# The gate's w_ada halves: one a block from block 17 to 80, in place of two a block from 58 to 89

## The edit

The gate's 64 halves are spread over blocks 17 to 80, one a block, always behind the block's second big product. Each half writes a PSUM column of its own with start and stop in its own group; VectorE adds the two columns and the bias in two operations once block 81 is reached. GpSimd issues the load of the next half at the end of a block's list, behind the four quarters of weights, in place of two places inside the list. The buffer stays the same one.

```diff
--- before.py
+++ after.py
@@ -13,6 +13,7 @@
 CONV_A = 3
 CONV_B = 31
 HALO = 32
+GATE_SPAN = 64
 H = 512
 T = 2 * H
 HH = HALO // 2
@@ -428,10 +429,11 @@
         def shift_upto(b):
             return KC + min(KC, KC * (b + 1) // CA)
 
-        gate_from = NWIN + 2
-        gate_upto = lambda b: 2 * KC + max(0, min(KC, (b + 1 - gate_from)))
-        gate_done = gate_from + KC - 1
-        assert gate_done < 2 * NWIN
+        gate_from = CA + 1
+        gate_at = {gate_from + i * GATE_SPAN // NA: 2 * NA + i for i in range(NA)}
+        assert len(gate_at) == NA
+        gate_done = max(gate_at)
+        assert gate_done < 2 * NWIN - 2
 
         def ada_buf(m):
 
@@ -441,10 +443,7 @@
 
         def ada_units(b):
             lo = shift_upto(b - 1) if b > 0 else KC
-            hi = shift_upto(b)
-            if b >= gate_from:
-                lo, hi = gate_upto(b - 1), gate_upto(b)
-            return range(2 * lo, 2 * hi)
+            return range(2 * lo, 2 * shift_upto(b))
 
         def program_pe(e):
             def ones(rhs, out, width=H):
@@ -455,16 +454,19 @@
                 buf, d_half, count = ada_buf(m)
                 e.wait_ge(d_half, count)
                 out = psS[:, 128 + u:129 + u]
+                start, stop = f == 0, f == 1
                 if m < NA:
                     out = ps_scale(u // 2)[:, u:u + 1]
                     if m % 4 == 0 and m >= 32:
                         e.wait_ge(v_g, 2 * (m // 4 - 7) if m < 48 else m // 4 - 3)
                 elif m >= 2 * NA:
+                    out = psS[:, 128 + m - NA:129 + m - NA]
+                    start, stop = True, True
                     e.wait_ge(a_sm, issued[0])
                 for k in range(KP):
                     ins = e.matmul(out, lhsT=buf[:, k * 128:(k + 1) * 128],
-                                   rhs=cact_b[:, f * KP + k:f * KP + k + 1], start=(f == 0 and k == 0),
-                                   stop=(f == 1 and k == KP - 1))
+                                   rhs=cact_b[:, f * KP + k:f * KP + k + 1], start=(start and k == 0),
+                                   stop=(stop and k == KP - 1))
                 ins.then_inc(p_ada, 1)
 
             def smallp(b):
@@ -549,6 +551,8 @@
                     ones(sq[:], psO)
                 for m in halves[:len(halves) // 2]:
                     ada(m)
+                if b in gate_at:
+                    ada(gate_at[b])
 
                 e.wait_ge(a_y0, b + 1)
                 e.wait_ge(v_t2, b + 1)
@@ -1306,8 +1310,15 @@
                 if b == gate_done + 1:
                     e.wait_ge(p_ada, 3 * NA)
                     e.wait_ge(p_small, len([b2 for b2 in small if b2 <= b]))
-                    e.tensor_tensor(out=gate[:], in0=psS[:, 128 + 2 * KC:128 + 3 * KC], in1=cn["b_gate"][:],
-                                    op=ALU.add).then_inc(v_gate, 1)
+                    for f in range(2):
+                        if f == 1:
+                            after()
+                        ins = e.tensor_tensor(out=gate[:], in0=psS[:, 128 + NA + f:128 + 2 * NA:2],
+                                              in1=(gate, cn["b_gate"])[f == 0][:], op=ALU.add)
+                        if f == 0:
+                            step(ins)
+                        else:
+                            ins.then_inc(v_gate, 1)
                 if b == HF + 2:
                     e.wait_ge(a_ln, 1)
                     e.reciprocal(out=hs, in_=hs).then_inc(v_hf, 1)
@@ -1432,8 +1443,6 @@
             ada_upto(NA + 5)
             for b in range(NB):
                 halves = ada_units(b)
-                if b >= gate_from and len(halves):
-                    ada_upto(halves[-1] + 1)
                 if b + 1 in phase_start[1:4]:
                     e.wait_ge(d_tr[3], 16 * (phase[b] + 1))
                 for i in (3, 1, 2, 0):
@@ -1441,12 +1450,12 @@
                         quarter(b + 2, i)
                     if i == 1 and b < CA:
                         ada_upto(min(halves[len(halves) // 2 - 1] + 6, 2 * NA))
-                    if i == 2 and b >= gate_from and len(halves):
-                        ada_upto(min(halves[-1] + 2, 3 * NA))
                 if b < CA:
                     ada_upto(min(halves[-1] + 6, 2 * NA))
                 if b == gate_from - 1:
                     ada_upto(2 * NA + 1)
+                if b in gate_at and gate_at[b] + 1 < 3 * NA:
+                    ada_upto(gate_at[b] + 2)
 
         def program_sp(e):
             def store_block(b):
```

## What the kernel has to compute

```python
def reference(x, c, norm_g, w_ada, b_ada, w_in, ...):
    c_act = jax.nn.silu(c)                       # (4, 4096)
    mod = c_act @ w_ada[l] + b_ada[l]            # w_ada: 4096 x 12288, f32
    shift, scale, gate = jnp.split(mod, 3, axis=-1)
    h = _rmsnorm(x, norm_g[l]) * (1.0 + scale[:, None, :]) + shift[:, None, :]
    proj = jnp.einsum("bsd,de->bse", h, w_in[l])         # 4096 x 14336
    ...                                          # two convolutional mixers make y_a, y_b
    y = jnp.concatenate([y_a, y_b], axis=-1)
    x = x + gate[:, None, :] * jnp.einsum("bse,ed->bsd", y, w_out[l])
    return _rmsnorm(x, final_g)
```

## Baseline

| | before |
|---|---|
| time, median of 3 runs | 4312.23 us |
| the profiled execution's own time | 4306.89 us |
| its span (slowest core) | 4305.3 us |
| spans of the 8 cores | 4274.5 to 4305.3 us |
| TensorE matmul busy | 3744.5 us (87%) |
| VectorE busy | 3033.4 us (70%) |
| GpSimd's DMA queue q0 | 402.70 MB, 58.2% of the 16 DMA engines |
| `aq` from `w_ada`, all 90 issues | 512 KB each, median 9.9 us from issue to landing |

### Profiler output for the unedited kernel

How to read it: one execution, slowest core, us unless ns; L and a number is a source line. 1 busy time by engine, 2 the same in 40 slices (tenths; PEclk the granted TensorE clock), 3 DMA queues, 4 the chain that set the end, 5 groups by cost and what they waited for, 6 DMA issues and landing times.

```text
span 4305.3 us, 66708 instructions; the slowest of 8 cores (4274.5 to 4305.3 us)
## 1 busy us (share of the span) xinstructions
PE 3744.5 (87%) x22818; PEld 1767.4 (41%) x22818; DVE 3033.4 (70%) x4106; ACT 826.4 (19%) x1237; POOL 405.9 (9%) x772
## 2 busy tenths in 40 slices
PE   0119999999999999999999999999999989888881
PEld 0014444444444444444444444444444434333330
DVE  1462222389999999888888788898998666555455
ACT  1201110122221111111221222222221222211110
POOL 1011111000000000011111111100000000000000
PEclk9959999999999999999999999999999999999995
DMA  9799999877767878769899999877777999999998
GB/s 188 159 168 174 183 182 185 157 157 158 153 129 148 175 171 172 165 130 169 161 175 170 169 178 173 161 151 152 146 133 175 196 223 226 234 209 235 234 233 292
DMA packets 298396, 769.40 MB, mean 179 GB/s; under 512 B 34768, under 2 KB 84048, under 8 KB 298064
## 3 DMA queue, kind: packets, MB, share of 16 engines
q0 software_dynamic: 110592, 402.70, 58.2%
q1 hardware_dynamic: 162704, 337.27, 25.9%
q10 hardware_dynamic: 24768, 25.17, 1.9%
HBM read 1011.72 MB, written 155.98 MB: 271 GB/s over the span
## 4 chain that ended last, share of the span: by engine, by line
PE 55%; DMA 27%; DVE 7%; issue 4%; SPq 4%; POOL 0%; ACT 0%; DVEq 0%; ACTq 0%; POOLq 0%
PE psY L494 29%; PE psZ L494 14%; DMA aq<-w_ada 9%; PE psX L494 9%; DMA yu<-w_ada 5%; DMA ub<-xT 4%; SPq L1617 3%; DMA zt_d<-ob 3%; DMA outT<-yu 2%; PE psS L484 2%; DMA ops<-pl_d 1%; DMA ob<-xT 1%; DVE ops L857 1%; PE psS L465 1%; DMA zr_d<-ob 1%
## 5 line engine op out<-in xcount | busy, mean ns | idle before, releaser
L494 PE MATMUL psY<-ops,wq 128*128 128x512 bf16 x6912 | 1542.2, 379 | 22.9 <-ACT ytmp L792 9.8
L494 PEld LDWEIGHTS psY<-ops,wq 128*128 128x128 bf16 x6912 | 675.5, 98 | 846.3 <-issue 38.3
L892 DVE SCALAR_TENSOR_TENSOR acc<-ub,c_wB,acc 128x512 f32<-128x512 f32 (+1 forms) x928 | 630.7, 746 | 0.0
L494 PE MATMUL psY<-ops,tt 128*128 128x512 bf16 x2304 | 549.1, 394 | 74.1 <-ACT ob L742 74.0
L494 PE MATMUL psZ<-ops,tt 128*128 128x512 bf16 x2304 | 527.0, 382 | 20.2 <-DVE ops L1374 20.2
L494 PE MATMUL psX<-ops,wq 128*128 128x512 bf16 x2304 | 537.6, 388 | 0.0
L494 PE MATMUL psZ<-ops,wq 128*128 128x512 bf16 x2304 | 521.2, 379 | 1.3 <-DVE ops L1287 1.3
L1413 POOL DMA_DIRECT2D wq<-w_in x448 | 236.7, 529 | 2384.4 <-PE psZ L494 1145.3
L494 PEld LDWEIGHTS psY<-ops,tt 128*128 128x128 bf16 x2304 | 227.5, 101 | 360.3 <-issue 120.1
L494 PEld LDWEIGHTS psZ<-ops,tt 128*128 128x128 bf16 x2304 | 226.7, 99 | 298.5 <-issue 31.8
L494 PEld LDWEIGHTS psZ<-ops,wq 128*128 128x128 bf16 x2304 | 225.1, 98 | 274.9 <-issue 4.7
(11 more groups left out here) (174 smaller groups left out, 2640.3 us busy)
## 6 DMA issues: line engine op xcount, KB each, us to landing
wq<-w_in POOLq DMA_DIRECT2D x448, 512.0 KB, 7.9
wq<-w_out POOLq DMA_DIRECT2D x128, 512.0 KB, 11.4
yu<-w_ada POOLq DMA_DIRECT2D x102, 512.0 KB, 18.6
aq<-w_ada POOLq DMA_DIRECT2D x90, 512.0 KB, 9.9
yu<-xT SPq DMA_DIRECT2D x64, 512.0 KB, 9.2
raw_d<-ob SPq DMA_DIRECT2D x25, 1024.0 KB, 20.3
ops<-pl_d ACTq DMA_DIRECT2D x12, 2048.0 KB, 17.7
yu<-raw_d SPq DMA_DIRECT2D x84, 256.0 KB, 5.9
```

The costliest lines, as they stand in the source:

```text
L494: ins = e.matmul(out[:, 0:H], lhsT=weights[j], rhs=op(j, r), start=(start and j == 0), stop=(stop and j == KP - 1), skip_group_check=True)
L892: ins = e.scalar_tensor_tensor(out=out, in0=src, scalar=tap(k), in1=out, op0=ALU.mult, op1=ALU.add)
```

## Forecast, written ahead of the run

The prediction took TensorE to bound blocks 17 to 89, busy in 99% of 800 to 1400 us. It summed 4312 + 214 of new waits - 44 of old ones = 4482 us, range 4395 to 4560.

## Measured

Run time went up by 10.8%.

The changed kernel takes 4774.4 us (median of 4 runs, 4765.15 to 4792.53) against 4311.95 us before: a ratio of 1.108, 95% interval 1.1045 to 1.1115. It is slower by some 462 us. In some runs the cores of one die are slower at a lower clock, whatever the kernel; the medians and spreads count them, the ratios leave them out. The prediction had the direction, but its 4482 us and its range (4395 to 4560) miss by far: the rise is 2.7 times the forecast one.

The account below looks back on a forecast made before the run.

Parts of the forecast that it names:

- 5.5 us ahead of use: Blocks 17 to 80: gate's load issued at 1327.57 us, its product due at about 1333.1, leaving 5.5 us for landing.
- the second addition on VectorE: Adding the gate's two columns: one small VectorE operation that nothing waits for; no time was put on it.
- a landing of 9.0 us in the median: Gate's loads in the new blocks: 9.0 + 0.1 - 5.5 = 3.6 us of TensorE wait a block, 227 us.
- the light traffic of the new stretch: Early new stretch: DMA share 0.72 against 0.90 may take half a microsecond off each wait; 3.4 us taken.
- 214 us in all: TensorE's new waits for the gate's loads in 63 blocks, 3.4 us each, added to the time before.
- the old 44 us of waits: TensorE's waits for the gate's load from 1910 us on, 43.6 us in 29 waits, expected to go.
- The way to the other side: New stretch: loads land in 6 us, waits 0.6 us each, 38 us; about 4306 us; chance of within 2% 0.11.
- The sum: Whole kernel: 4312 us before, plus 214 of new waits, less 44 of old ones, gives 4482 us.

## Review

### Why the prediction was right on the direction and wrong on the size

**The main cause, shown.** The changed kernel issues the load of each gate half behind the block's last quarter of weights (quarter 0), 5.7 us before TensorE can use it, while such a load took 11.0 us to land in the median. TensorE, which sets the time in these blocks, waited for it in all 64, 389.7 us in all, and the product behind each wait ran in part at 1.2 GHz, which cost 124 us more (549.1 to 673.0 us). With nothing else changed but the issue moved to the head of the block's list, the kernel took 4248.9 us in place of 4774.4.

**Right: what bounds the kernel, and where the load is issued.** The prediction said that TensorE bounds these blocks and that the load goes out half a microsecond behind quarter 0 and 5.5 us ahead of use. The timeline after shows the issue at 1418.37 us and the end of the product before the gate's at about 1424.0 us, 5.7 us later. It also said that nothing waits for the second addition on VectorE; no such wait appears.

**Right: the kind of work costs nothing by itself.** It took loads and small matmuls as unchanged in sum, and their new blocks as no cost. With the gate's product moved behind the fifth big product, same loads and same columns in the same blocks, the kernel took 4260.3 us in a single run, below the 4312 of before.

**Wrong: the landing.** The step was "a landing of 9.0 us in the median", lowered a little for the light traffic of the new stretch, hence 3.4 us of wait a block and 214 us in all. Measured were 11.0 us of landing in the median, 6.1 us of wait in the mean and 389.7 us in all: 176 of the 292 us by which the forecast fell short. The 9.0 us was one median over two places of GpSimd's list, neither of them the new one. Read apart in the trace of the kernel before, the 32 loads issued at the head of the list took 8.1 us and the 32 issued just ahead of quarter 0, 3.45 us before the new place, took 10.1 us; 40.7 of the old 44 us of waits stood behind these. The same load took 6.8 us when issued at the head of the list, 10.2 us just ahead of quarter 0, and 10.8 us at the end of the list with nobody waiting for it. The way to the other side, landings of 6 us as the fastest, did not come either: the changed kernel's fastest took 7.1 us. The mean DMA share of a stretch (0.72), from which the forecast took half a microsecond off, did not show what was in flight at the moment of the issue. From 1480 to 2003 us the landing was 14.4 us in the median and most waits 7.6 to 11 us. There SyncE issued a 512 KB load of its own (`yu` from `xT`) within 1.5 us of each of the gate's 15 loads. Of the 62 loads from 860 to 2960 us, the 21 with such a neighbour took 13.7 us in the median and the other 41 took 10.1 us. That SyncE's transfers are what made these long was not tried alone, and stays open. The kernel before could have warned in a second way: its quarter 0, issued at 1327.04 us, took 9.7 us to land.

**Wrong: a term that was missing.** The sum had waits, and no change of the clock. In the trace after, the product behind a wait of 10.43 us begins with its weight loads 0.43 us apart in place of 0.216, at a granted clock of 0.50, and the granted clock of the first 540 us of the new stretch is 0.90 against 1.00 before. It adds about 1.9 us behind each wait (124 us over 64); with the 176 us of the landing that makes 300, against the 292 missed. That the wait is what does it was shown by putting an extra product of 3.45 us into each wait: 217 us more work, the waits down from 374.3 to 191.8 us between 860 and 2960 us, the products behind them down by 52 us (from 121 us above the full-clock time to 69), and the kernel took 4740.6 us, not more. The kernel before had this on a small scale: behind six waits of 2 to 3 us the product took 4.45 us in the mean, in place of 3.45. The Trainium skill, TensorE: Matmul & The Clock Gate, section "HAM oscillation — how this bites in real kernels", describes a kernel whose wait for each tile drops the clock again for the next one, every time. The trace agrees: behind every one of the changed kernel's waits for the gate's load that its timeline shows whole the next product took 4.7 us or more in place of 3.45, so each wait was paid twice.

**The sum as it should have been.** 4312 + (390 - 44) for the waits + 124 for the clock = 4782 us, against 4774 measured; waits for other engines, which moved by some 10 us either way, are left out. With the load issued one place earlier in GpSimd's list, ahead of quarter 0, it holds as well. To the 4249 us of the kernel with the load at the head of the list come the longer waits for `aq` (103.7 - 15.0 = 89 us over the whole kernel) and the slower product (578.7 - 542.2 = 37 us). That makes 4375 us, against 4381 in a single run.

**Right: the old waits go.** The 44 us of waits in blocks 58 to 89 did go, and what they were worth shows where the new ones are absent. With the load issued at the head of the list, 4248.9 us is 1.4% under the kernel before (interval 0.9 to 1.9%), 60 us, for 44 us of waits and some 7 to 10 us of slow products behind them; the few microseconds left lie inside the interval.

### What to carry to other kernels

When a load through a single buffer is moved, set its distance from issue to use against the landing of transfers issued at that same moment of the block, not against a median over other places or the mean DMA share; a load that must wait for its buffer is best issued by the first free slot behind the release, here a whole block ahead (6.8 us of landing against 25 us of distance). On TensorE, where it sets the time, count waits like these (6.1 us in the mean) twice: once as they stand, and once for what the product behind them loses, here 1.9 us on 3.45. When idle time repeats in every block, spreading work out is free only if each piece stays as far ahead of its use as it was.

### What the runs showed of the hardware that was not expected

- A wait of 2 to 3 us already lowered the clock in many cases: the big product behind it, 3.45 us at the full clock, took 4.45 to 5.13 us in the mean of each kernel, by being either at 3.45 us or mostly near 5.1. And a wait of 10 us cost the clock no more than one of 4: behind waits of 4 to 6 us the product took 5.6 us in the mean, behind those over 8 us 5.5.
- Work added into idle time came back with a profit: one more big product a block, 217 us, and the time fell from 4774.4 to 4740.6 us.
- The same 512 KB load landed in 6.8, 10.2 or 11.0 us in the median, by where in GpSimd's list for a block it was issued: at its head, just ahead of the last quarter of weights, or behind it. The Trainium skill, DMA: Bandwidth & Descriptors, section "Issuing engines are not separate DMA queues", says that transfers started by any of the engines run on the same 16 DMA engines and interleave. The landings agree with that (13.7 us in the median with a load of SyncE's issued within 1.5 us, 10.1 without), though no run here took SyncE's transfers away.
